# Four units of the first expert loaded into places beside the ring, in a two-layer decoder trunk

**Profile.** The page is one execution under the profiler, slowest core; times in us unless marked ns, Lnnn a source line. Parts: engine busy times, 40 slices in busy tenths (PEclk is TensorE's granted clock), DMA queues, the critical chain, the costliest instruction groups (busy, mean ns, idle before and its releaser), DMA issues.

```text
span 1217.2 us, 15724 instructions
## 1 busy us (share of the span) xinstructions
PE 1202.1 (99%) x6377; PEld 907.8 (75%) x6377; DVE 737.4 (61%) x769; ACT 593.7 (49%) x645; POOL 67.8 (6%) x55
## 2 busy tenths in 40 slices
PE   9999999999999999999999999999999999999996
PEld 8778888888888888888777666777567776667762
DVE  6867766656445857767665745755546664566532
ACT  6667435444436467446545434544535444454430
POOL 0600001000000600000000000000000000000001
PEclk9999999999999999999999999999999999999999
DMA  9753558555554454367999999999999999999997
GB/s 378 302 197 117 182 184 295 184 202 178 184 197 173 169 177 141 136 248 275 408 425 428 385 424 416 428 428 418 424 416 430 427 421 415 427 429 426 429 423 299
DMA packets 36590, 384.82 MB, mean 316 GB/s; under 512 B 4337, under 2 KB 4337, under 8 KB 7985
## 3 DMA queue, kind: packets, MB, share of 16 engines
q1 hardware_dynamic: 34672, 374.83, 76.8%
q0 software_dynamic: 1696, 8.66, 1.9%
q10 hardware_dynamic: 144, 0.26, 0.1%
HBM read 379.80 MB, written 7.61 MB: 318 GB/s over the span
## 4 chain that ended last, share of the span: by engine, by line
PE 91%; DMA 2%; DVE 2%; issue 2%; ACT 1%; POOL 1%; SPq 0%; DVEq 0%; ACTq 0%; POOLq 0%
PE ps L621 22%; PE ps L623 21%; PE ps L622 21%; PE ps L1728 18%; PE ps L1254 3%; DMA ring<-in_pairs 1%; PE ps L1624 1%; DMA h<-in_x 1%; PE ps L1612 1%; DVE wl L616 1%; POOL rst L759 1%; PE ps L1313 1%; ACT wh L598 0%; PE ps L1600 0%; DVE mix L2088 0%
## 5 line engine op out<-in xcount | busy, mean ns | idle before, releaser
L616 DVE TENSOR_TENSOR wl<-raw,wh 128x2048 fp32r<-128x2048 f32 x170 | 391.9, 2307 | 259.8 <-ACT wh L598 259.2
L598 ACT ACTIVATE wh<-raw 128x2048 fp32r<-128x2048 f32 x170 | 325.4, 1917 | 262.5 <-PE ps L623 243.6
L621 PE MATMUL ps<-wh,XT 128*128 128x512 f32 x856 | 341.7, 399 | 1.2 <-DVE wl L616 1.1
L623 PE MATMUL ps<-wh,XT 128*128 128x512 f32 x856 | 333.8, 390 | 0.0
L622 PE MATMUL ps<-wl,XT 128*128 128x512 f32 x856 | 333.6, 390 | 0.0
L621 PEld LDWEIGHTS ps<-wh,XT 128*128 128x128 f32 x856 | 160.7, 188 | 52.2 <-issue 16.2
L623 PEld LDWEIGHTS ps<-wh,XT 128*128 128x128 f32 x856 | 160.7, 188 | 34.5
L622 PEld LDWEIGHTS ps<-wl,XT 128*128 128x128 f32 x856 | 160.9, 188 | 30.9
L616 DVE TENSOR_TENSOR wl<-ring,wh 128x2048 fp32r<-128x2048 f32 x48 | 109.9, 2290 | 79.5 <-ACT wh L598 79.2
L598 ACT ACTIVATE wh<-ring 128x2048 fp32r<-128x2048 f32 x48 | 91.9, 1914 | 101.7 <-PE ps L623 90.8
L1728 PE MATMUL ps<-raw,few_X 128*64 128x256 f32 x768 | 88.2, 382 | 0.0
(11 more groups left out here) (296 smaller groups left out, 1151.9 us busy)
## 6 DMA issues: line engine op xcount, KB each, us to landing
raw<-in_pairs SPq DMA_DIRECT2D x76, 2048.0 KB, 13.1
ring<-in_pairs SPq DMA_DIRECT2D x52, 2048.0 KB, 13.5
raw<-in_units SPq DMA_DIRECT2D x86, 1024.0 KB, 4.9
raw<-in_lasts SPq DMA_DIRECT2D x6, 1024.0 KB, 13.6
y_rows<-in_zeros POOLq DMA_DIRECT2D x7, 512.0 KB, 7.9
raw<-in_boot SPq DMA_DIRECT2D x5, 512.0 KB, 7.1
y_rows<-xs POOLq DMA_DIRECT2D x4, 512.0 KB, 10.9
ring<-in_lasts SPq DMA_DIRECT2D x2, 1024.0 KB, 10.9
```

What stands on the lines that cost most here:

```text
L598: nc.scalar.activation(wh[:, U.split_slot(j), :], U.raw(j), ACT.Copy).then_inc(hi_ready, 1)
L616: nc.vector.tensor_tensor(wl[:, s, :], U.raw(j), wh[:, s, :].bitcast(F32), ALU.subtract).then_inc(lo_ready, 1)
L621: nc.tensor.matmul(o, xh, bh, start=start, stop=False)
L623: return nc.tensor.matmul(o, xl, bh, start=False, stop=stop)
```

**Starting point.**

| | us |
|---|---|
| timed runs, median of 3 | 1219.22 (1218.50 to 1219.36) |
| the profiled execution | 1219.02 |
| its span | 1217.2 |
| PE busy | 1202.1 (99%) |
| VectorE busy | 737.4 (61%) |
| ScalarE busy | 593.7 (49%) |
| GpSimd busy | 67.8 (6%) |
| DMA, mean over the span | 316 GB/s |
| moved by all DMAs | 384.82 MB |

**Task.**

```
for layer in 0, 1:
    h = h + mixers(rms_norm(h))                 # differential attention and retention, gated
    n = rms_norm(h)
    layer 0:  h = h + (silu(n @ w1) * (n @ w3)) @ w2
    layer 1:  logits = n @ w_router; the two best of 8 experts, weights by softmax
              h = h + sum over experts e of weight[:, e] * (silu(n @ w1[e]) * (n @ w3[e])) @ w2[e]
```

**Modification.** Expert 0's units 8, 9, 14 and 15 are loaded one by one into four places that are used once (`ONCE`, `load_once`): `once_0` over the retention's decay table, `dead` and tables that are dead by then (`cos`, `sin`, `turn_t`, `lamp` move there), `once_1` over the late part of the gated buffer `moe_gT`, whose high and low parts are now interleaved, `once_2` over `XT_f`, and `once_3` over `xs`. Each load waits for the end of what lay there. All other loads go through the ring as before (`RING_LOADS`). `FEW_FROM` is 4, so the order of use begins

```diff
--- before.py
+++ after.py
@@ -72,8 +72,12 @@
 
 
 CHAIN = tuple(p for p in range(E) if p not in SMALL)
-FEW_FROM, FEW_ALONE = 6, 12
+FEW_FROM, FEW_ALONE = 4, 12
 RING = 5
+
+
+FIRST_LOADS = [(0, 0, 2), (0, 2, 2), (0, 4, 2), (0, 6, 2), (0, 8, 1), (0, 9, 1), (0, 10, 2), (0, 12, 2), (0, 14, 1), (0, 15, 1)]
+ONCE = [(0, 8, 1), (0, 9, 1), (0, 14, 1), (0, 15, 1)]
 
 
 def loads_of(p):
@@ -86,17 +90,20 @@
     chain = [load for p in CHAIN for load in loads_of(p)]
     few = [load for p in SMALL for load in loads_of(p)]
     n_chain, n_few = (sum(count for _, _, count in loads) for loads in (chain, few))
-    loaded, taken, done, n = [], [], 0, 0
+    taken, done, n = [], 0, 0
     for load in chain:
-        loaded.append(load)
-        taken.append(load)
         n += load[2]
         due = max(0, n - FEW_FROM) * (n_few - FEW_ALONE) // (n_chain - FEW_FROM)
         while due - done >= few[0][2]:
-            loaded.append(few[0])
-            taken.insert(len(taken) - 1, few[0])
+            taken.append(few[0])
             done += few.pop(0)[2]
-    return loaded + few, taken + few
+        taken.append(load)
+    taken += few
+    loaded = [load for load in taken if load[0] != 0 or load[1] >= FIRST_LOADS[-1][1] + FIRST_LOADS[-1][2]]
+    for i in range(1, len(loaded)):
+        if loaded[i][0] in CHAIN and loaded[i - 1][0] in SMALL:
+            loaded[i - 1], loaded[i] = loaded[i], loaded[i - 1]
+    return FIRST_LOADS + loaded, taken
 
 
 def units_in(loads):
@@ -107,7 +114,8 @@
 LOADED, IN_USE = units_in(LOADS), units_in(TAKEN)
 NUMBER = {unit: MOE_BASE + k for k, unit in enumerate(LOADED)}
 USED = {NUMBER[unit]: MOE_BASE + k + 1 for k, unit in enumerate(IN_USE)}
-LOAD_OF = {NUMBER[p, j + a]: (i, a) for i, (p, j, count) in enumerate(LOADS) for a in range(count)}
+RING_LOADS = [load for load in LOADS if load not in ONCE]
+LOAD_OF = {NUMBER[p, j + a]: ((p, j, count), a) for p, j, count in LOADS for a in range(count)}
 
 
 def is_whole(n):
@@ -149,7 +157,7 @@
 
 COLS, COLS_W = _columns([("g_attn", DEPTH * KC), ("ident", P), ("g_ffn", DEPTH * KC), ("g_sub", DEPTH),
                          ("g_qk_t", 2 * DEPTH),
-                         ("freq", NF), ("mask", P), ("iota", P), ("before", P), ("fold", E), ("wr", KC * E),
+                         ("freq", NF), ("mask", P), ("iota", P), ("before", P), ("fold", E), ("wr", KC * E), ("pad", 2),
                          ("decay", HEADS * SEQ)])
 GROUP = 32
 FIRST = 3
@@ -176,6 +184,7 @@
     c["iota"] = np.broadcast_to(i, (P, P))
     c["before"] = i[:, None] < i[None, :]
     c["fold"] = i[:, None] % GROUP == np.arange(E)[None, :]
+    c["pad"] = np.zeros((P, 2))
     return {k: v.astype(np.float32) for k, v in c.items()}
 
 
@@ -219,11 +228,12 @@
         assert place[0] <= arena_at + 4 * ZRV
         ring_1 = nc.alloc_sbuf_tensor_at("ring_1", [P, 2 * UNIT], F32, offset=arena_at + 4 * ZRV)
         place[0] = arena_at + 4 * (ZRV + 2 * UNIT)
-        gT_at = place[0]
-        moe_gT_h = over("moe_gT_h", FC * P, F32R)
-        moe_gT_l = over("moe_gT_l", FC * P, F32R)
         moe_sgm = over("moe_sgm", 512)
         moe_gbuf = over("moe_gbuf", 512)
+        gT_at = place[0]
+        moe_gT = over("moe_gT", FC * 2 * P, F32R)
+        once_1_at = place[0] - 4 * UNIT
+        assert once_1_at >= gT_at + 4 * 2 * P * 12 and once_1_at >= arena_at + 4 * (QKT + KC * SEQ)
         assert place[0] <= arena_at + 4 * MIX_WORDS
         back = [nc.alloc_sbuf_tensor_at(f"back{r}", [P, D], F32, offset=gT_at + 4 * D * r) for r in range(2)]
         back.append(y_back_rows)
@@ -246,7 +256,11 @@
         hn = nc.alloc_sbuf_tensor_at("hn", [P, TT * D], F32, offset=xt_at + 4 * 2 * KC * P)
         h = sb("h", [P, TT, D])
         xs = sb("xs", [P, TT * D])
+        cols_at = (nc.sbuf_base + 31) // 32 * 32
         cols = sb("cols", [P, COLS_W])
+        once_0_at = cols_at + 4 * COLS_LAST
+        dead = sb("dead", [P, UNIT - (COLS_W - COLS_LAST)])
+        place[0] = cols_at + 4 * COLS_W
         ring_4_at = (nc.sbuf_base + 31) // 32 * 32
         ring_4 = sb("ring_4", [P, 2 * UNIT])
         rows = nc.alloc_sbuf_tensor_at("rows", [P, ROWS_W], F32, offset=ring_4_at + 4 * (2 * UNIT - ROWS_W))
@@ -271,14 +285,16 @@
         lamv = row("lam").rearrange("p (a l d) -> p a l d", a=4, l=DEPTH)
         pos_i = sb("pos_i", [P, TT], I32)
         pos_f = sb("pos_f", [P, TT])
-        cos = sb("cos", [P, TT, NF])
-        sin = sb("sin", [P, TT, NF])
+        cos = over("cos", TT * NF)[:, :].rearrange("p (t f) -> p t f", t=TT)
+        sin = over("sin", TT * NF)[:, :].rearrange("p (t f) -> p t f", t=TT)
         ang = sb("ang", [P, 3, TT, NF])
         pair = ang[:, :, :, :].rearrange("p a t f -> p (a t f)")[:, 0:3 * MIDDLE * MIDDLE]
         pair = pair.rearrange("p (a r e) -> p a r e", a=3, r=MIDDLE)
-        turn_t = sb("turn_t", [P, DEPTH, 4, TT, 2, DA_HALF])
+        turn_t = over("turn_t", DEPTH * 4 * TT * 2 * DA_HALF)[:, :]\
+            .rearrange("p (l k t a d) -> p l k t a d", l=DEPTH, k=4, t=TT, a=2)
         g_subs = sb("g_subs", [P, DEPTH])
-        lamp = sb("lamp", [P, 2, DEPTH, HD])
+        lamp = over("lamp", 2 * DEPTH * HD)[:, :].rearrange("p (a l d) -> p a l d", a=2, l=DEPTH)
+        assert place[0] <= once_0_at + 4 * UNIT
         lams = sb("lams", [P, 2, DEPTH])
         lame = sb("lame", [P, 2, DEPTH])
         lamn = sb("lamn", [P, DEPTH])
@@ -317,6 +333,8 @@
 
         ring = [raw[:, 0:2, :].rearrange("p a n -> p (a n)"), ring_1[:, :], raw[:, 2:4, :].rearrange("p a n -> p (a n)"),
                 raw[:, 4:6, :].rearrange("p a n -> p (a n)"), ring_4[:, :]]
+        once = [nc.alloc_sbuf_tensor_at(f"once_{k}", [P, UNIT], F32, offset=at)[:, :]
+                for k, at in enumerate((once_0_at, once_1_at, arena_at + 4 * ZV))] + [xs[:, :]]
         ps = ctx.enter_context(nc.psum_tensor("ps", [P, 8, 512], F32))
 
 
@@ -329,6 +347,7 @@
         lo_first = sem("lo_first")
         landed = [sem(f"landed{s}") for s in range(RAW)]
         loaded = [sem(f"loaded{s}") for s in range(RING)]
+        once_in = [sem(f"once_in{k}") for k in range(len(ONCE))]
         hi_ready = sem("hi_ready")
         lo_ready = sem("lo_ready")
         unit_used = sem("unit_used")
@@ -528,15 +547,20 @@
 
                 n = self.number(j)
                 if self.in_ring(j):
-                    i, half = LOAD_OF[n]
-                    return ring[i % RING][:, half * UNIT:(half + 1) * UNIT]
+                    of, half = LOAD_OF[n]
+                    if of in ONCE:
+                        return once[ONCE.index(of)]
+                    return ring[RING_LOADS.index(of) % RING][:, half * UNIT:(half + 1) * UNIT]
                 return raw[:, n % self.raw_slots, :]
 
             def landed(self, j):
 
                 n = self.number(j)
                 if self.in_ring(j):
-                    i, _ = LOAD_OF[n]
+                    of, _ = LOAD_OF[n]
+                    if of in ONCE:
+                        return once_in[ONCE.index(of)], 16
+                    i = RING_LOADS.index(of)
                     return loaded[i % RING], 16 * (i // RING + 1)
                 s = n % self.raw_slots
                 if self.raw_slots == RAW:
@@ -559,11 +583,27 @@
 
             return max(n for n in range(MOE_BASE) if n % RAW in slots)
 
+        def load_once(eng, p, j):
+
+            k = ONCE.index((p, j, 1))
+            if k == 0:
+                eng.wait_ge(ret_w, 4 * DEPTH)
+                eng.wait_ge(zr_ready, DEPTH)
+            elif k == 1:
+                eng.wait_ge(unit_used, MOE_BASE)
+            elif k == 2:
+                eng.wait_ge(logit, 2)
+            else:
+                eng.wait_ge(gat, 2)
+                eng.wait_ge(hn_rows, 2)
+            of = pairs_d[j // 2][:, j % 2 * UNIT:(j % 2 + 1) * UNIT]
+            eng.dma_start(once[k], of).then_inc(once_in[k], 16)
+
         def load_ring(eng, i, e):
 
-            p, j, count = LOADS[i]
+            p, j, count = RING_LOADS[i]
             if i >= RING:
-                q, first, n = LOADS[i - RING]
+                q, first, n = RING_LOADS[i - RING]
                 m = NUMBER[q, first + n - 1]
                 eng.wait_ge(*((unit_used, used(m)) if is_whole(m) else (lo_ready, SPLIT_NO[m] + 1)))
             elif i == 1:
@@ -673,7 +713,7 @@
 
         tok = [slice(t * P, (t + 1) * P) for t in range(TT)]
         gT3 = [g[:, :].rearrange("p (c t n) -> p c t n", c=FC, t=TT) for g in (gT_h, gT_l)]
-        moe_gT3 = [g[:, :].rearrange("p (c t n) -> p c t n", c=FC, t=1) for g in (moe_gT_h, moe_gT_l)]
+        moe_gT3 = [moe_gT[:, :].rearrange("p (c a t n) -> p a c t n", c=FC, a=2, t=1)[:, a] for a in range(2)]
         xs3 = xs[:, :].rearrange("p (t n) -> p t n", t=TT)
 
         def mx(off, words):
@@ -716,12 +756,15 @@
                     for u in range(FFN_UNITS):
                         load_unit(sp, U, u, units_d[DENSE_BASE + u])
             e_of = {0: 0}
-            for i, (p, _, _) in enumerate(LOADS):
```

(9 more changed lines are left out.)

**After the run.** Change in run time: +0.20%.

The change makes the kernel 2.3 us slower: 1221.24 us (median of 13 runs, 1220.41 to 1222.06) against 1218.94 us (13 runs of the kernel before). The ratio is 1.0020, with a 95% interval of 1.0012 to 1.0027. The forecast was 1223.1, range 1218.2 to 1226.3; the result lies in the narrow gap between rival B (to 1221) and the forecast's own case A (from 1221.5). The profiled execution took 1221.24 us with a span of 1219.5, so its trace can be set against the earlier trace rows directly.

What follows compares the result with a forecast made beforehand. The load stream was taken to set the end, with PE waiting in its tail. A 5.7 us lag at the restart, less 1.6 made up, left 4.1: 1219.0 + 4.1 = 1223.1 us, range 1218.2 to 1226.3.

Steps and rivals of the forecast that it cites:

- rival B: Nearly nothing: the lag is made up between 668 and 742 us and PE bounds; 1218 to 1221 us, 19%.
- case A: The forecast itself: the load stream stays late to the end; 1221.5 to 1225.5 us, 62%.
- What bounds the kernel: Expert phase: balanced, stream 0.28 us a step slower than PE; the stream decides the end, PE waiting in its tail.
- the 1.0 us saved at 560: PE's stop before 559.96 vanishes, saving 1.0 us, which gives nothing at the end.
- normed_rows costs nothing where it goes: ScalarE before `gathered_hi(0)`: its 2.55 us fit in 4.93 us idle, cost 0, at most 2.55 us.
- The loads one by one: Loads up to the 26th unit: ring stands still, 2.8 issued at 601.5, stream 5.7 us behind at the restart.
- What of it is left: Stream after the restart: 1.6 us of the 5.7 made up, 4.1 left; bounds 0 and 5.7 + 1 us.
- Where PE meets it: Expert phase: short stops from 619 to 660 us, the largest late; stops do not add to the lag.
- The stop at 7.18: Late expert pair, loaded after 5.32: lands at 1173.4, 4.6 us late for PE.
- The extra DMAs and the data layouts at 0: Two more DMAs in a full queue cost 0; moved or interleaved tables cost 0, bounded by 0.1 us.
- C: Rival: the ring does not stand still, the stream stays ahead and PE loses two large waits; 1216.6 us, 11%.
- D: Rival: whole lag plus 1 us for small transfers, 1225.7 us, or a price per load, 1228.7 us; 8%.

Runs made afterwards that it cites:

- e_rows_early: The kernel before with only `normed_rows()` moved ahead of `gathered_hi(0)`; 1217.73 us, ratio 0.9989.
- e_late_rows: The changed kernel with `normed_rows()` back in its old place between two splits; 1221.21 us, ratio 1.0017.
- e_ring_order: The changed kernel, same places and units in them, but SP issues ring loads in the order of use; 1218.05 us, ratio 0.9993.
- e_hold_short: The kernel before with one added wait: SP holds the load of 0.16 until unit 2.5 is used; 1220.02 us, ratio 1.0015.
- e_hold_long: The kernel before with one added wait: SP holds the load of 0.16 until unit 0.12 is used; 1224.86 us, ratio 1.0048.
- e_end: The changed kernel with 7.18 loaded ahead of 5.32, as in the kernel before; 1221.19 us, ratio 1.0019.
- e_dmas: The kernel before with each of expert 1's 16 pairs loaded by two 1 MB DMAs instead of one; 1218.93 us, ratio 1.0006.
- e_places: The changed kernel with units 0.10 to 0.13 beside the ring instead of 0.8, 0.9, 0.14 and 0.15; 1217.95 us, ratio 0.9988.
- e_change_few6: The changed kernel with `FEW_FROM` back at 6, so expert 2 is used one step later; 1228.23 us, ratio 1.0078.
- e_best: The kernel before with `normed_rows()` early and 0.10 to 0.13 beside the ring, `FEW_FROM` 6, other loads in old order; 1218.74 us, ratio 1.0001.

**Why the prediction was right in its sign, and where its size was off.**

**What bounds the kernel**: the stream sets the end, PE waits in its tail; held. The last pair starts 2.4 us late, and that is the whole result; it was to land at about 1205 and landed at 1203.17. But the statement that the 1.0 us saved at 560 "gives nothing, because the end goes by the stream" failed. e_rows_early, with nothing but that saving, is 1.3 us faster (0.2 to 2.6): the stream's issues hang on PE. In the change it does give nothing, and for another reason: `FEW_FROM` = 4 had removed that stop already (e_late_rows).

**normed_rows costs nothing where it goes**: held, no stop at 548 and none at 560.

**The loads one by one**: held to some tenths. 16 units by 551, 2.6 at 591.77 (591.8), 2.8 at 601.66 (601.5), DMA share 0.01 between 580 and 592, five issues from 601.66 to 603.86. The 26th unit landed 0.8 us later than reckoned (0.2 by the issue, 0.6 by a landing of 8.3 instead of 7.7 us), so the lag was 6.4 and not 5.7. That this order is the cause is shown: with the order alone mended (e_ring_order) 3.3 us come back, and with a hole alone put in (e_hold_short, e_hold_long) the loss comes back, larger for the larger lag.

**What of it is left**: this is the mis-sized term. I took 1.6 us as made up; it was 4.0 at the end (3.9 by the 84th unit, and 4.7 and 4.5 by then in the two kernels with a hole). The prediction had the right figure in hand, 4.2 us from the 403 GB/s of the earlier trace rows, and used it as a bound only, taking the one landing with an empty queue as the value. But a stream also loses time that shows in no empty queue: in the kernel before, pairs 1.2, 1.4 and 2.28 landed 6.1, 5.7 and 5.35 us after the load ahead of them, where 4.9 is full rate. The late stream got nearly all of that back. So 1223.1 was 1.9 us too high: 2.4 us too little made up, against a lag 0.7 us too small. The range held because rival B's times were in it. 1219.0 + 6.4 - 4.0 = 1221.4, where 1221.24 was measured.

**Where PE meets it**: stops of 0.5, 0.3 and 0.95 us at 610, 620 and 640 us, much as said (2.8 was to be just in time). The stop at 7.18 was to be 4.6 us and was 0.94. The pair landed at 1156.38 + 15.73 = 1172.1 instead of 1173.4 (the lag again), and PE came to it at 1171.3, not at 1168.75: the stops on the way and the third wait for `few_gT` had already made PE late. This term was no part of the sum, and e_end shows that it costs nothing. The third wait for `few_gT` I had not seen.

**The extra DMAs and the data layouts at 0**: held, within 0.2 us (e_dmas) and within what e_ring_order leaves, which has all the layouts of the change and is not slower than the kernel before.

**The rivals**: B had the made-up lag right and its mechanism (668 to 742 us), but took the whole lag for made up; the truth lies between A and B, nearer to B in that term. C is what e_ring_order and e_places are, and its 1216.6 was too good by 1.4 us; in e_places PE waits only 0.2 us for loads, so PE bounds there, with 2.1 us of waits for `few_gT` instead of 1.4. Of D, the whole lag fell with the 4.0 us made up, and the price of each load with e_dmas.

**What to carry to other kernels.**

Loading ahead pays only if the place that a load takes is free again when its turn comes round. In a ring with one issuing queue, order the ring loads by when each is done with, and give the places outside the ring to those that are loaded early and used late; count what the queue's head waits for, five loads on.
To see how much of a delay a stream makes up, take the rate of the stretches (403 against 427 GB/s), not only the moments in which its queue is seen empty. And where issues hang on PE's uses, a stop of PE counts although the stream sets the end.
When PE and DMA are balanced to 3%, as here, being earlier is worth at most what the ring holds: 8.8 us of lead had shrunk to 1.3 by the 67th unit.

**What the runs showed that was not expected.**

Five waits of PE, of 1.8, 2.4, 3.1, 3.1 and 3.35 us, are followed by a stretch at a granted clock of 0.66 (0.76 over 7 us at the first): pairs of 5.2 and 5.4 us instead of 3.67 (e_change_few6), eight matmuls of 3.5 and 3.3 instead of 1.94 us (e_hold_long, e_hold_short), sixteen of 5.34 instead of 3.65 (e_hold_short). Waits of up to 1.4 us had no such tail. The tail costs 1.3 to 1.7 us in these rows whatever the length of the wait, and no table of waits lists it.
Sixteen more DMAs of 1 MB in a full queue cost 0.7 us in all.
e_best has two groups of times 3 us apart. Its one profile does not tell them apart; the mean granted clocks point to such a tail, but that is open.
